# More landing places for weights and another spread of gathered row tiles in a two-block transformer pass

**Trace summary.** The page is one execution under the profiler, slowest core; times in us unless marked ns, Lnnn a source line. Parts: engine busy times, 40 slices in busy tenths (PEclk is TensorE's granted clock), DMA queues, the critical chain, the costliest instruction groups (busy, mean ns, idle before and its releaser), DMA issues.

```text
span 3126.9 us, 19121 instructions
## 1 busy us (share of the span) xinstructions
PE 1944.9 (62%) x6975; PEld 1233.4 (39%) x6975; DVE 2071.4 (66%) x2009; ACT 752.1 (24%) x887; POOL 931.3 (30%) x522
## 2 busy tenths in 40 slices
PE   7989999979796887888888879778810000000000
PEld 5877888767662344333333344554400000000000
DVE  5867888766678336322222243884399999999998
ACT  4767777745550111000000001221100000000000
POOL 0000000000002124011111110662028568888886
PEclk9999999989998999999999988758955555555555
DMA  6968999974578989899999998879879989999999
GB/s 259 355 259 323 379 371 368 346 271 162 219 265 307 369 342 412 354 379 361 370 376 371 376 350 325 338 298 364 344 268 405 359 334 422 421 409 416 422 421 375
DMA packets 160873, 1083.93 MB, mean 347 GB/s; under 512 B 17403, under 2 KB 25627, under 8 KB 32268
## 3 DMA queue, kind: packets, MB, share of 16 engines
q1 hardware_dynamic: 86844, 545.55, 45.6%
q0 software_dynamic: 73936, 537.17, 43.7%
HBM read 1080.51 MB, written 2.15 MB: 346 GB/s over the span
## 4 chain that ended last, share of the span: by engine, by line
PE 28%; DMA 27%; POOL 18%; DVE 15%; issue 6%; ACT 5%; SPq 0%; DVEq 0%; POOLq 0%; ACTq 0%
DMA ring<-in_weights_dram 26%; POOL row L1944 18%; PE ps L530 16%; PE ps L516 5%; DVE w_lo L1343 4%; DVE resid L1495 3%; ACT w_hi L963 3%; PE ps L521 2%; DVE row L1469 2%; PE ps L495 1%; DVE work L1401 1%; PE ps L798 1%; DVE top_pos L1404 1%; DVE work L1790 1%; DVE work L1408 1%
## 5 line engine op out<-in xcount | busy, mean ns | idle before, releaser
L1469 DVE CUSTOM_DVE_ANT_0 row<-row,xn 128x2048 f32<-128x2048 f32 x256 | 585.1, 2290 | 566.0 <-PE ps L530 528.9
L1944 POOL DMA_INDIRECT row<-in_peer_u_dram,expert x256 | 410.3, 1603 | 1768.6 <-PE ps L530 910.0
L530 PE MATMUL ps<-ring,act 128*128 128x512 f32 (+1 forms) x1504 | 696.8, 615 | 104.3 <-DMA ring<-in_weights_dram 101.4
L1495 DVE SCALAR_TENSOR_TENSOR resid<-row,route,resid 128x2048 f32<-128x2048 f32 x256 | 601.7, 2350 | 112.4 <-PE ps L530 86.6
L1944 POOL DMA_INDIRECT row<-in_peer_v_dram,expert x256 | 517.2, 2020 | 366.2 <-DVE resid L1495 255.9
L1343 DVE TENSOR_TENSOR w_lo<-ring,w_hi 128x2048 fp32r<-128x2048 f32 (+2 forms) x196 | 436.1, 2228 | 124.1 <-ACT w_hi L963 83.3
L530 PEld LDWEIGHTS ps<-ring,act 128*128 128x128 f32 x1504 | 290.9, 200 | 477.8 <-issue 314.8
L963 ACT ACTIVATE w_hi<-ring 128x2048 fp32r<-128x2048 f32 (+2 forms) x196 | 366.0, 1868 | 194.9 <-DMA ring<-in_weights_dram 144.6
L530 PE MATMUL ps<-ring,hid 128*128 128x512 f32 x512 | 233.6, 607 | 37.0 <-DMA ring<-in_weights_dram 37.0
L516 PE MATMUL ps<-w_hi,act_hi 128*128 128x512 f32 (+1 forms) x752 | 214.8, 408 | 16.4 <-ACT w_hi L963 11.3
L521 PE MATMUL ps<-w_lo,act_hi 128*128 128x512 f32 (+1 forms) x752 | 206.7, 397 | 2.3 <-DVE w_lo L1343 2.2
(11 more groups left out here) (192 smaller groups left out, 1577.3 us busy)
## 6 DMA issues: line engine op xcount, KB each, us to landing
ring<-in_weights_dram SPq DMA_DIRECT2D x424, 1024.0 KB, 7.3
resid<-in_weights_dram SPq DMA_DIRECT2D x56, 1024.0 KB, 6.9
ring<-in_weights_dram SPq DMA_DIRECT2D x14, 816.0 KB, 9.1
row<-in_peer_u_dram,expert POOLq DMA_INDIRECT x256, 9.0
kv_mem<-bias_rows SPq DMA_DIRECT2D x4, 1024.0 KB, 13.7
row<-in_peer_v_dram,expert POOLq DMA_INDIRECT x256, 8.9
ring<-in_weights_dram SPq DMA_DIRECT2D x14, 256.0 KB, 3.2
kv_mem<-in_norm_mix_g_dram SPq DMA_DIRECT2D x2, 1024.0 KB, 8.9
```

The lines of the kernel that those rows point to most:

```text
L530: mm = e.matmul(ps[bank][:, :m], x[:, k, :], landed(n)[:, at + c:at + c + m], start=begin, stop=ends and k == ks[-1][0], **nochk)
L1469: e.tensor_tensor_reduce(out=rows[s][:, :], in0=rows[s][:, :], in1=xn[:, :], scale=1.0, scalar=0.0, op0=ALU.mult, op1=ALU.add, accum_out=h ...
L1495: e.scalar_tensor_tensor(resid[:, t, :], rows[s][:, :], route[:, t, j:j + 1], resid[:, t, :], ALU.mult, ALU.add).then_inc(*added_row.tick( ...
L1944: e.indirect_dma_start(rows[s][:, :], None, tables[which], bass.IndirectOffsetOnAxis(ap=expert[:, t, j:j + 1], axis=0)).then_inc(row_in[s] ...
```

**Starting point.**

- median of three executions: 3118.32 us
- profiled execution, its own time: 3128.74 us
- span of the profile: 3126.9 us
- TensorE busy: 1944.9 us (62%)
- VectorE busy: 2071.4 us (66%)
- ScalarE busy: 752.1 us (24%)
- GpSimd busy: 931.3 us (30%)
- moved by the transfers: 1083.93 MB, mean 347 GB/s
- weights and other plain transfers (queue 1): 545.55 MB
- gathers (queue 0): 537.17 MB
- first product of the second pass on weights: 922.1 us
- last one begins: 2277.2 us

**Computes.**

```python
def first_block(x, ...):                      # depth 1
    h = x + stick_breaking_attention(rms_norm(x, norm_mix_g), w_qkv, q_g, k_g, w_o)   # w_qkv 2048x6144
    return h + jnp.square(jax.nn.relu(rms_norm(h, norm_mlp_g) @ w_in)) @ w_out        # hidden 8192

def second_block(x, ...):
    h = x + hybrid_mixer(rmsnorm(x, attn_norm), w_in, ..., w_out)
    h = h + peer(rmsnorm(h, ffn_norm), wq, subkeys, u, v)                              # wq 2048x2048
    return rmsnorm(h, final_norm)

def peer(...):
    ...                                       # 8 heads x top 16 of 128x128 experts: idx, gate [T, 8, 16]
    h = jax.nn.gelu(jnp.einsum('cd,chkd->chk', xc, u[ic]))
    return jnp.einsum('chk,chkd->cd', gc * h, v[ic])
```

**Change tried.** The second pass gets up to six more landing places, each in a stretch of the order of units in which its memory is not otherwise used: `work` from 5120 on (from the third qkv panel to kv), three quarters of `kv_mem` (from the first hidden panel to kv) and `hid32` (from kvb to the end). So there are three places at the start of the pass, four from the third qkv panel, seven in the hidden layer, three in kv and four from kvb on. The number of gathered tiles that VectorE takes per unit of weights becomes one in qkv and wo, three in four units in the hidden layer, one in four in mix and wq; in kv, kvb and q2 it stays one in two, and in the two attention stages two per step. VectorE's wait on TensorE within a panel is for the unit eight back, not two. The clearing of `late` (in `kv_mem`) moves behind the hidden layer.

```diff
-        places_in = [ring[:, i, :] for i in range(RING)] + [resid[:, 1, :]]
-        SHARED_UNTIL = first[0, ("wq", 0)]
+        places_in = [ring[:, i, :] for i in range(RING)] + [resid[:, 1, :], region(5120, D)]
+        places_in += [kv_mem[:, i, :] for i in (0, 1, 3)] + [hid32[:, :, :].rearrange("p k q -> p (k q)")]
+        X1_LANDING, ROUTE_LANDING, KV_LANDING, HID_LANDING = 3, 4, (5, 6, 7), 8
+        landing_times = {X1_LANDING: (0, first[0, ("wq", 0)]),
+                         ROUTE_LANDING: (first[1, ("qkv", 2)], first[1, ("kv",)]),
+                         HID_LANDING: (first[1, ("kvb",)], len(sizes))}
+        landing_times.update({s: (first[1, ("in", 0)], first[1, ("kv",)]) for s in KV_LANDING})
...
-            s = min(range(RING + (n < SHARED_UNTIL)), key=lambda i: last_user[i])
+            s = min((i for i in range(len(places_in)) if i < RING or landing_times[i][0] <= n < landing_times[i][1]),
+                    key=lambda i: last_user[i])
...
-                slot_steps[name, u] = (u % 2) if name != ("qkv", 0) or u > 2 else 0
+                if name[0] in ("qkv", "wo"):
+                    slot_steps[name, u] = int(name != ("qkv", 0) or u > 2)
+                elif name[0] in ("in", "out"):
+                    slot_steps[name, u] = int(u % 4 != 3)
+                elif name[0] in ("mix", "wq"):
+                    slot_steps[name, u] = int(u % 4 == 3)
+                else:
+                    slot_steps[name, u] = u % 2
...
-                        q.wait_ge(*unit_used.at(first[t, name] + u - 2))
+                        q.wait_ge(*unit_used.at(first[t, name] + u - UNITS))
...
                 norm("n2", t, wide)
-                if t:
-                    q.wait_ge(*stick_o.at((t, NG[t] - 1)))
-                    e.memset(late[:, 0:1536], 0.0).then_inc(*cleared.tick(1))
...
                 norm("n3", t, wide)
+                if t:
+                    e.memset(late[:, 0:1536], 0.0).then_inc(*cleared.tick(1))
...
                         if previous[n] >= 0:
                             q.wait_ge(*landing_free(previous[n]))
+                        elif slot_of[n] == ROUTE_LANDING:
+                            q.wait_ge(*route_cut.at((0, 1)))
+                        elif slot_of[n] in KV_LANDING:
+                            q.wait_ge(*stick_o.at((1, NG[1] - 1)))
+                        elif slot_of[n] == HID_LANDING:
+                            q.wait_ge(*used(1, ("out", NH - 1)))
```

More of the change, by code:

```diff
@@ L349, in chunk_no @@
             return [(u * len(pieces[name]) + i, at) for i, at in pieces[name]]
-        landing = [sem(f"weights_in{i}") for i in range(RING + 1)]
+        landing = [sem(f"weights_in{i}") for i in range(len(places_in))]
         x_in = [sem(f"x{i}_in") for i in range(3)]
@@ L1980, in before @@
                 if u == 0 and name == ("wq", 0) and t == 0:
-                    q.wait_ge(*landing_free(last_user[RING]))
+                    q.wait_ge(*landing_free(last_user[X1_LANDING]))
                     e.dma_start(resid[:, 1, :], ins["x"][0, P:2 * P, :]).then_inc(x_in[2], 16)
```

**After the run.** Change in run time: -3.0%.

The changed kernel takes 3023.14 us (three executions, 3017.15 to 3027.93) against 3118.32: the ratio is 0.9699, with a 95% interval of 0.9644 to 0.9753. The span of the profiled execution is 3021.3 us against 3126.9, 105.6 us less. By the diff the second pass gets five more landing places, of which at most four are in use at a time (not six): one in `work`, three in `kv_mem`, one in `hid32`.

The account below looks back on a forecast made before the run. It took weight transfers to bound the second pass (368 GB/s, rising to 400). Costs of 41 + 25 + 21 - 12 = 75 us against 132 saved gave 57 less, cut to 53: 3065 us, 8 times in 10 within 3012 to 3122.

Parts of the forecast that it names:

- the gathered tiles behind the pass run at 2.45 us each: Behind the second pass: row tiles run at the gathers' pace, 2.45 us each; removing 54 saves 132 us.
- qkv grows by 25 us and wo by 21: Second pass: 22 more tiles make qkv 25 us longer, at 400 GB/s with routing; eight more cost wo 21.
- 7 for the routing: Start of qkv: some 7 us more for the routing, where transfers lag at 284 GB/s.
- the hidden layer would run at 400 GB/s and grow by 41 us: Hidden layer, second pass: 32 more tiles make 234 MB, taking 585 us at 400 GB/s against 544.
- fewer tiles and a fourth place late in the pass give back about 12 us: Late second pass: about 12 us back, estimated from 335 GB/s there, short of any limit.
- VectorE's order might delay a residual sum: Second pass: VectorE serves tiles in order and may delay a residual sum; gain cut from 57 to 53 us.
- the 4 us set aside for it: Allowance for a delayed residual sum on VectorE: the forecast gain cut from 57 to 53 us.
- The way to slower: Second pass: 368 GB/s is already the reachable rate; costs 150 us against 132, total 3136; chance of slower 0.12.
- The mechanism, that more loads in flight raise the rate: Second pass: more places keep more weights in flight, lifting transfers from 368 GB/s to 400.

**Why the prediction was right, and where its reading was off.**

The main cause of the gain is the landing places (a place holds one unit of weights, 128 x 2048 floats, and a gathered tile has the same size). With them alone, and every gathered tile where it was before, the kernel took 3017.0 us; with places and tiles together 3023.1; before, 3118.3. With the new spread of tiles and no added place it took 3066.8. With three places a unit's load begins only when the unit three before it has been used, and beside a gather it takes long: in the hidden layer of the kernel before, a ring load landed 8.9 us after its issue (median), TensorE then used it for about 3.5 us (10.58 us for three), and (8.9 + 3.5) / 3 = 4.1 us per unit is near the measured 551.2 / 128 = 4.3. That is slower than the transfers allow, for 422 GB/s would move the stage's 201 MB in 477 us; nor was TensorE the limit: it was busy for 475 of the 551 us, and for as little as 452 on the same products with the places and half as many tiles in the stage. A fourth place brought the stage to 489.6 us, seven to 481.0, at 419 GB/s. That the places set the pace is what these runs show; that they do it through this round trip is worked out from the medians. Three units on TensorE without a gap, and the issues of transfers in the hidden layer of the kernel before (count, size, median us from issue to landing):

```profile
1540.67 10.58 PE L530 MATMUL ps<-ring,act 128*128 128x512 f32 x24 [0.46 <-DMA ring<-in_weights_dram]
...
ring<-in_weights_dram SPq DMA_DIRECT2D x125, 1024.0 KB, 8.9
row<-in_peer_u_dram,expert POOLq DMA_INDIRECT x64, 10.0
```

And in that stage of the kernel with all the places and the old spread of tiles:

```profile
kv_mem<-in_weights_dram SPq DMA_DIRECT2D x53, 1024.0 KB, 21.7
ring<-in_weights_dram SPq DMA_DIRECT2D x51, 1024.0 KB, 21.7
...
row<-in_peer_u_dram,expert POOLq DMA_INDIRECT x64, 9.7
```

Each load takes longer from issue to landing, since more of them share a rate that rose only from 366 to 419 GB/s, and that is harmless: (21.7 + 3.5) / 7 = 3.6 us per unit.

From there on the tiles are an exchange at about par. At the ceiling a tile costs 1.0486 MB / 422 GB/s = 2.5 us wherever it is moved. Against the kernel with the places alone, the changed one takes 45 us more in qkv, 18 in wo and 90 in the hidden layer, and 5 less in mix and wq: 148 us, for 135 saved behind the pass. In the timed runs the two differ by 6 us, which is less than their intervals tell apart.

The Trainium skill (DMA: Bandwidth & Descriptors, section "Queues, rings and completion order") says that each transfer engine takes turns between the queues that have work for it, a packet at a time; the trace agrees as far as it goes, with one unit per 4.97 us where weights and gathers were both always waiting. The same page of the Trainium skill (section "Bandwidth") has 425 GB/s for a 16 MB load by one core whose neighbour is idle, and about 358 for each of two that stream at once. Here one core's hidden layer ran at 417 GB/s for 570.8 us, near the first figure; no run here has two cores.

The prediction, 3065 us (3012 to 3122), point by point:

- That the gathered tiles behind the pass run at 2.45 us each and 54 of them are 132 us: measured 130 for the time behind the pass, with 53 gathers fewer there.
- That qkv grows by 25 us and wo by 21: measured 25 and 19. The exact 25 is luck. At the prediction's 400 GB/s qkv would lose 40 of its 240 us and get 58 for its 22 tiles and 7 for the routing; measured, it lost 20 with the places alone, and the tiles put 45 on.
- That the hidden layer would run at 400 GB/s and grow by 41 us: mis-sized. It ran at 417 and grew by 20. The trace of before already showed a figure nearer to it, 422 GB/s in a mixed stretch, which the prediction had quoted and then discounted.
- That fewer tiles and a fourth place late in the pass give back about 12 us: mis-sized. Kv to the mixer gave 10 and mix and wq 24, together 33. With the places alone, kv to the mixer fell by 10 and mix and wq by 18 without losing a tile, so most of it was the place.
- That VectorE's order might delay a residual sum: it did. TensorE waited 22.9 us before the hidden layer, where it had waited 4.7; these 18 us are nearly all of the 19 by which wo grew, and while it lasted VectorE got its gathered tiles one per 4.97 us. So it is the cost of the tiles in wo seen from TensorE, and the 4 us set aside for it were not a term of their own. A wait for VectorE in qkv grew too, from 27.3 to 36.0 us.
- The way to slower, that 366 to 368 GB/s is all that interleaved weights and gathers reach: refuted even with three places, where the spread alone ran the hidden layer at 401 GB/s and the kernel at 3066.8 us.

The forecast of 53 us less, against 95 measured, erred in these two sizes. The larger fault is one of attribution, which the total hides: the sum set 132 us for the 54 moved tiles against a cost of the pass, and never asked what the places do by themselves. By its own 400 GB/s, with no tile moved, the hidden layer's 200 MB take 500 us instead of 544 and qkv's 80 MB take 207 with the routing instead of 240: 77 us less, more than the 53 forecast for the whole change. The mechanism, that more loads in flight raise the rate, was right; that moving the tiles pays as well was not, once the transfers are full. What should have shown how much the places are worth is the product: three places, a round trip of 12 us, one unit per 4.1.

**What to carry to other kernels.**

A share of transfer time near 0.96 does not say that the transfers are at their ceiling; compare the rate with the best stretch of the same trace. Split a change of two parts and price each alone before adding them up. Where an engine waits for loads, work out places against the round trip (landing plus use) before anything else: here one buffer more was worth 62 us in a stage, and the three after it 9. Moving transfers from one stage to another pays only while the receiving stage has transfer time to spare; once it runs at the ceiling the exchange is at about par. And taking transfers out of a stage that TensorE limits loses: a tile taken out gave back 0.8 us there and cost 2.5 behind the pass.

**What was not expected of the hardware.**

The share of busy transfer engines stood at 0.96 with 366 GB/s (hidden layer before), at 0.98 with 373 (the places with fewer tiles) and also with 401 (the new spread without places), and at 1.01 with 417 to 419 (the change, and the places alone): from the first to the last the share rose by 5% where the rate rose by 14%. Why the share stays so high at the lower rates is not shown. And the mixed stream of plain loads and gathered rows reached 422 GB/s in the changed kernel's wo stage, the same as the stretch of gathers alone from 2550 to 2800 us of the kernel before (422), so mixing the two cost no rate there.
